# Where the second copy of the shared keys comes from, in a two-layer streaming encoder: TensorE products or ScalarE copies

**Profile.** One profiled execution on the slowest core, in us unless ns is written; L12 is line 12 of the kernel. 1 busy time (PEld: TensorE's weight loads), 2 busy tenths in 40 slices (PEclk: granted clock), 3 DMA queues, 4 the chain that ended last, 5 costly groups with the idle time before them and its releaser, 6 DMA issues.

```text
span 1634.6 us, 25907 instructions
## 1 busy us (share of the span) xinstructions
PE 1589.3 (97%) x10150; PEld 1448.9 (89%) x10150; DVE 813.8 (50%) x1202; ACT 585.3 (36%) x815; POOL 151.5 (9%) x227
## 2 busy tenths in 40 slices
PE   4999999999999999999999999999999999999998
PEld 3999998879998799998879999987899879999987
DVE  3433442467658643443364444326675685444424
ACT  3322222264445522222262222224535644222222
POOL 5000000010242010000010000000105310000000
PEclk8999999999999999999999999999999999999999
DMA  9677744653345567444557744355534273444432
GB/s 350 187 238 233 242 129 154 206 168 104 103 135 168 167 214 236 121 125 153 181 184 231 233 129 128 129 180 180 142 105 129 83 231 104 122 125 120 134 121 86
DMA packets 253127, 266.01 MB, mean 163 GB/s; under 512 B 11728, under 2 KB 216654, under 8 KB 253043
## 3 DMA queue, kind: packets, MB, share of 16 engines
q1 hardware_dynamic: 230944, 183.52, 37.3%
q0 software_dynamic: 22080, 81.26, 14.5%
q10 hardware_dynamic: 18, 0.04, 0.0%
HBM read 258.70 MB, written 6.09 MB: 162 GB/s over the span
## 4 chain that ended last, share of the span: by engine, by line
PE 90%; DVE 5%; ACT 2%; DVEq 1%; SPq 1%; DMA 1%; issue 1%; ACTq 0%
PE ps L1869 20%; PE ps L1871 19%; PE ps L1870 19%; PE ps L1914 7%; PE ps L1916 7%; PE ps L1918 7%; PE ps L1832 2%; DMA w_ada_g<-in_w_ada_dram 1%; PE ps L1950 1%; PE ps L1948 1%; PE ps L1949 1%; DVE x L1343 1%; PE ps L1931 1%; SPq L517 1%; PE ps L2204 0%
## 5 line engine op out<-in xcount | busy, mean ns | idle before, releaser
L1869 PE MATMUL ps<-act_hi,w_hi 128*128 128x384 f32 x1696 | 572.6, 338 | 0.0
L1871 PE MATMUL ps<-act_hi,w_lo 128*128 128x384 f32 x1696 | 567.1, 334 | 0.0
L1870 PE MATMUL ps<-act_lo,w_hi 128*128 128x384 f32 x1696 | 566.8, 334 | 0.0
L1256 DVE TENSOR_TENSOR w_lo<-w_raw,w_hi 128x2048 fp32r<-128x2048 f32 x158 | 363.7, 2302 | 237.7 <-ACT w_hi L885 206.3
L1869 PEld LDWEIGHTS ps<-act_hi,w_hi 128*128 128x128 f32 x1696 | 318.4, 188 | 10.3 <-issue 9.9
L885 ACT ACTIVATE w_hi<-w_raw 128x2048 fp32r<-128x2048 f32 x128 | 245.3, 1917 | 226.9 <-PE ps L1918 226.9
L1870 PEld LDWEIGHTS ps<-act_lo,w_hi 128*128 128x128 f32 x1696 | 318.5, 188 | 0.0
L1871 PEld LDWEIGHTS ps<-act_hi,w_lo 128*128 128x128 f32 x1696 | 318.3, 188 | 0.0
L945 ACT ACTIVATE silu_g<-ps 128x384 f32<-128x384 f32 x88 | 43.3, 492 | 551.2 <-PE ps L1871 551.2
L1386 DVE TENSOR_TENSOR hid_f<-silu_g,ps 128x384 f32<-128x384 f32 x88 | 48.8, 554 | 377.7 <-ACT silu_g L945 377.7
L1914 PE MATMUL ps<-w_hi,hid_hi 128*128 128x512 f32 x480 | 148.6, 391 | 0.0
(11 more groups left out here) (412 smaller groups left out, 1535.7 us busy)
## 6 DMA issues: line engine op xcount, KB each, us to landing
w_raw<-in_w_ffn_in_dram SPq DMA_DIRECT2D x176, 512.0 KB, 5.1
w_ada_sb<-in_w_ada_dram POOLq DMA_DIRECT2D x45, 1024.0 KB, 7.1
w_raw<-in_w_ffn_out_dram SPq DMA_DIRECT2D x88, 512.0 KB, 4.1
w_raw<-in_w_in_dram SPq DMA_DIRECT2D x46, 512.0 KB, 4.6
w_ada_g<-in_w_ada_dram POOLq DMA_DIRECT2D x16, 1024.0 KB, 5.5
w_raw<-in_w_out_dram SPq DMA_DIRECT2D x16, 512.0 KB, 4.7
w_ada_g<-in_w_ada_dram SPq DMA_DIRECT2D x5, 1024.0 KB, 11.9
w_ada_s<-in_w_ada_dram POOLq DMA_DIRECT2D x3, 1024.0 KB, 9.7
```

The source lines that it names most:

```text
L1256: dve.tensor_tensor(w_lo[slot][:], w_raw[slot][:], w_hi[slot][:].bitcast(F32), ALU.subtract).then_inc(lo_ready.sem, 1)
L1869: pe.matmul(out, w, a, start=first, stop=False)
L1870: pe.matmul(out, w, al, start=False, stop=False)
L1871: return pe.matmul(out, wl, a, start=False, stop=last)
```

**Old kernel.**

- time, median of 3: 1635.41 us
- profiled execution: its own time, its span: 1636.23 us, 1634.6 us
- granted TensorE clock, mean: 0.991
- TensorE matmul busy: 1589.3 us, 97%
- VectorE busy: 813.8 us, 50%
- ScalarE busy: 585.3 us, 36%
- GpSimd busy: 151.5 us, 9%
- TensorE's share of the chain that ended last: 90%

**Task.**

```python
(qa, ka, va, qb, kb, vb, rb, gb, qc, kc, vc, qi, ki, wi) = jnp.split(h @ w_in, SPLIT_POINTS, axis=-1)
...
s = jnp.einsum('bqhd,bld->bqhl', q_idx, k_idx).astype(jnp.float32) * (D_IDX ** -0.5)
score = jnp.einsum('bqh,bqhl->bql', w_idx.astype(jnp.float32), jax.nn.relu(s))
score = jnp.where(admissible[None], score, -jnp.inf)
_, idx = lax.top_k(score, n_sel)
...
logits = jnp.einsum('bqhd,bqnd->bqhn', q, k_sel).astype(jnp.float32) * (DH_C ** -0.5)
```

**Modification.** ScalarE fills both halves of each doubled key from the lower 64 partitions of `U`, with one copy per half. The two products, their identity tile, its setup on GpSimd and the semaphore between TensorE and ScalarE go. The tiles placed behind `dup_eye` in SBUF move down by its 512 bytes per partition.

```diff
@@ setup
-        dup_eye = place("dup_eye", [P, P])
...
-        dup_mm = sig("dup_mm", 2)
...
-                         (restart, 1.0), (dup_eye, 0.0), (spread, 0.0), (sb_mask_c, 0.0), (head_rows, 0.0),
+                         (restart, 1.0), (spread, 0.0), (sb_mask_c, 0.0), (head_rows, 0.0),
...
-            keep_where(dup_eye[0:64, :].rearrange("p (a n) -> p a n", a=2), [[0, 2], [-1, 64]], 0, 1, ALU.not_equal, 1.0)
@@ ScalarE, copy_kvi
-                    for n, dst in ((1, ki_dup), (0, kc_dup)):
-                        act.wait_ge(dup_mm.sem, dup_mm.at(l, n + 1))
-                        act.activation(dst[:], ps[:, 6 + n, 0:N], ACT.Copy).then_inc(dup_ready.sem, 1)
+                    for dst, tile in ((ki_dup, KI), (kc_dup, KV)):
+                        for rows in (slice(0, 64), slice(64, 128)):
+                            ins = act.activation(dst[rows, :], U[0:64, tile, :], ACT.Copy)
+                        ins.then_inc(dup_ready.sem, 1)
@@ TensorE, turn_kvi
-                    for n, tile in enumerate((KV, KI)):
-                        pe.matmul(ps[:, 6 + n, 0:N], dup_eye[0:64, :], U[0:64, tile, :], start=True, stop=True).then_inc(dup_mm.sem, 1)
```

**Predicted.** TensorE was taken as the bound where the change acts. Two layers at 1.7 us save 3.4, later waits take back 0.2: 1635.41 - 3.4 + 0.2 = 1632.2 us, 8 times in 10 between 1631.2 and 1633.5.

**Outcome.** Run time stayed within half a per cent, down by 0.3%.

The changed kernel takes 1630.82 us (median of 8 runs, 1629.58 to 1632.15) against 1635.57 us before (8 runs, 1632.43 to 1637.26): 4.75 us less, a ratio of 0.997, 95% interval 0.9961 to 0.9979. The profiled execution took 1630.33 us, its span 1628.7 us, which is 5.9 us less than that of the profiled execution before.

What follows compares the result with a forecast made beforehand.

Steps and rivals of the forecast that it cites:

- The bound: Middle of the input projection's third unit: TensorE runs projection, transposes and doubled-identity products with hardly a gap, so it bounds there.
- GpSimd's half a microsecond: GpSimd's setup at the start: about half a microsecond is dropped, given no term in the sum.
- The size of the stop: TensorE's stop in the third unit: 2.23 us, about 0.53 for six transposes alone; 1.7 us saved a layer, 3.4 in two.
- the end of the four copies: ScalarE, four 64-partition copies for two of 128: about 0.8 us later, ending by some 373.4 us, before scores at about 379.
- The rival of copies of 2 us each: ScalarE's 64-partition SBUF copies run some 2 us each, end near 380 us, delay scores: about 1637 us; slower 0.04.
- 0.2 us that later waits "may take back": Later in the mixing, a few waits on VectorE and GpSimd may take back some tenths; 0.2 us taken off the gain.

**Why the prediction was too small by a third.**

**The bound was right.** The prediction took TensorE as the bound in the changed stretch. With the two products formed again but read by nobody the kernel took 1635.73 us against 1635.76 before; with the identity tile and its setup put back alone, 1631.23 against 1630.82 for the changed kernel. So the main cause of the gain is that TensorE no longer stops for the products. ScalarE's copies bring nothing, and GpSimd's half a microsecond and the moved addresses bring nothing at an equal clock (1630.90 and 1630.95 us at 0.992).

**The size of the stop was right.** It said 1.7 us a layer and 3.4 in all, by setting the stop before (2.23 us) against 0.09 us for each transpose that stays. The stop after is 0.57 us, 1.66 less in each layer, 3.3 in all, of the 4.75 us measured. Executions of equal granted clock agree: the 19 of the kernel before that read 0.992 average 1634.5 us, the ten of the changed kernel 1631.0, so 3.5 us.

**ScalarE was right in kind, low in size.** It put the end of the four copies at 373.4 us and they ended at 373.8, since one takes about 0.53 us. Their reader comes at about 379 us; nothing waits. The rival of copies of 2 us each did not happen.

**The step that failed is what the sum held beside the stops: 0.2 us that later waits "may take back", and nothing for TensorE's clock in the rest of the program, which was left at what it had been without a reason.** The sum was 3.4 us less 0.2, with the range ending at 1631.2. No wait took anything back: in the profiled executions the changed kernel leads by 1.65 us behind the changed place and by 1.65 us 85 us later, and TensorE's waits on VectorE from there to the second feed-forward are the same, 1.2, 0.6 and 0.5 us. Wherever the clock is whole, the stretches behind the change take the same time with the products and without, to 0.06 us. What came instead had the other sign. TensorE's clock falls to 1.2 GHz for 3.4 or 6.8 us at one or more of four places, the end of the linear attention and the start of the second feed-forward in each layer, behind stretches in which TensorE waits in pieces; two executions of the changed kernel had it at different ones (3.4 us at each place of layer 1 in one, 6.8 us at the second feed-forward of layer 0 in the other). The kernel before spent 3.4, 3.4 and 6.8 us so in the middle of its profiled execution, the changed one 3.4 and 3.4; where they differ, the marks that both pass move by 0.9 to 1.5 us in stretches that nobody edited, 2.6 us in all; with the 3.3 us of the stops that is the 5.9 us between the two profiled executions.

Over all executions the mean granted clock is 0.9909 before (53) and 0.9923 after (15), and 0.0014 of 1631 us is 2.3 us at full clock. What such time costs is seen in the kernel before: its 18 executions at 0.990 average 1636.8 us, its 19 at 0.992 average 1634.5, so 2.3 us for 3.3 us at full clock, 0.7 of it. In the traces 3.4 us at half clock, 1.7 us at full clock, cost 1.0 us at the one place and 1.3 to 1.5 at the other, so 0.6 to 0.9 of it. 0.7 of 2.3 us is 1.6 us, and 3.3 and 1.6 make 4.9 us, against 5.0 us between the means (1635.74 and 1630.76 us). The medians are 4.75 apart. This last sum is an estimate: the mean clock also holds the start of the program, where eight traces show 10.2 to 20.5 us at half clock and reach a mark near 58 us up to 2.3 us apart, and no execution but the profiled ones shows where its clock was low.

That the clock is a cause and not only a companion was shown by filling: with two unread products of 1.46 us in TensorE's 2.4 us wait ahead of the second feed-forward, the clock stayed whole there in all four places of two traces, where it fell in 9 of 12 places of the six unfilled traces; the changed kernel took 1628.77 us, the kernel before 1634.13 against 1636.55 unfilled. The products cost nothing themselves: the stretch took 25.3 us with them, as it does without them at a whole clock, and 26.6 to 28.2 us where the clock fell. The Trainium skill, "TensorE: Matmul & The Clock Gate", Part 1, says that "the default state is throttled, and activity releases the throttle", and the filled waits agree. The same page of the Trainium skill, Terms, gives the penalty of throttled time as that time × (1 − K/N), K/N being the share of the clock that is passed, which at half clock is the full half; here it is 0.6 to 0.9 of that half. That these places are partly bound by other engines' operands may be why; it was not tested.

**What stays open.** Less time at the lower clock after a shift by 1.66 us a layer was found twice, in two sets of executions (a mean clock of 0.9922 and 0.9924 after, 0.9907 to 0.9912 in the sets of before). Why this shift and not another does so was not found. It was weaker in the kernel with the identity tile's setup put back, whose TensorE work is that of the changed kernel: its ten executions average 1631.75 us at a mean clock of 0.9914, 4.0 us under the kernel before, and the one with a trace, its slowest, had 13.7 us at half clock in the middle of the program, as much as the kernel before and twice the 6.8 us of the changed one. With four products in place of two, a shift the other way, the mean clock was better as well (0.9916), and the step was 1.8 us in place of the 2.6 that its stops give. And the two filled kernels were 5.4 us apart where equal clocks would have left 3.3 to 3.5; in their traces 2.5 us of the distance lie at the end of the linear attention, which was not filled and where the clock still fell in both, and 1.8 us at the start of the program, which differs as much between executions of one kind anyway. So the 3.3 us are the stops', shown by experiment. The further 1.4 us are less time at the lower clock, repeated in this kernel, but that the shift brings it is not explained, and it is not to be counted on in another.

**What to carry to other kernels.**

Where TensorE is busy without a gap on both sides of a small piece of work, the piece costs the distance from its first start to the next unit's first start, less what a comparable stop without it shows; moving it to an idle engine gives just that back. When the sum is near a hundredth or less of the program, look also at every place where the granted clock falls: they were not the same between two executions of one kernel here. Compare stretches between marks that both kernels pass, each with its own granted clock, before believing the rest; the mean clock of a whole execution also holds its start. A wait of TensorE that ends at the start of dense products is worth a trial with unread work that fits inside it, where the trace shows the clock low behind it.

**What the runs showed of the hardware.**

Adding work made the program faster: 1.46 us of unread products in a 2.4 us wait, in both layers, brought the kernel before from 1636.55 to 1634.13 us, and the changed one from 1630.8 to 1628.8 (on another chip). The clock fell to half with TensorE 97% busy over the program and no wait longer than 2.4 us close ahead of these places; 3.4 us of it cost 1.0 us at one place and 1.3 to 1.5 us at another. The cost of a pair of fp32 products with 64 rows and 384 columns is not proportional: the first pair lengthens a stop by 1.66 us, a second pair by 1.29. Of the 0.37 us between them 0.18 lie between the transposes and the first product, 0.19 in the first pair itself. A ScalarE copy of 64 partitions by 384 elements out of SBUF took 0.53 us, no less than the 0.49 us of 128 partitions out of PSUM. With the source the same, a copy of 64 partitions by 256 elements out of PSUM took 0.379 us and one of 128 partitions 0.378: fewer partitions save nothing, so filling two halves costs twice.
